# Six even units instead of four computed in two parts along k, with the bias turned through the modulation's banks

## The diff under test

Six units are made in two parts, in six banks: units 4 and 5 of the order take the banks `big` 2 and 3, with the hidden state as the stationary operand. Six half-unit passes of k blocks 0 to 3 come ahead of the column gathers of the upper half, where there were four. The normed x of k blocks 4 to 7 is copied out of `big` 2 and 3 into SBUF by ScalarE first (`y_kept`). VectorE splits the third pair's low part after upper tile 4. The constants and bias rows are loaded ahead of the fifth and sixth pair of halves, and the wait for the last upper tile stands before them on the queue. The bias is turned through two banks of `aux`, two matmuls behind each of the last four half units. The 24 further tiles are given out from unit 2 on.

```diff
-EVEN_TILES = (0, 2, 2, 2, 2, 2, 2, 2, 2, 2, 2, 1, 1, 1, 1, 0)
-HALVED = 4
+EVEN_TILES = (0, 0, 2, 2, 2, 2, 2, 2, 2, 2, 2, 2, 2, 1, 1, 0)
+HALVED = 6
...
-        halved_bank = [acc[:, 0], acc[:, 1], big[:, 0], big[:, 1]]
+        halved_bank = [acc[:, 0], acc[:, 1], big[:, 0], big[:, 1], big[:, 2], big[:, 3]]
...
-        lower_gain = sem("lower_gain")
+        lower_gain, y_kept = sem("lower_gain"), sem("y_kept")
...
             def load_halves(n):
+                if n >= RAW:
+                    sp.wait_ge(s_lo, 2 * (n - RAW + 1))
                 for part in (0, 1):
-                    u, k = EVEN[2 * (n % 2) + part], KT // 2 * (n // 2)
-                    dst = w_raw[:, n, part * UNIT // 2:(part + 1) * UNIT // 2].rearrange("p (k n) -> p k n", k=KT // 2)
+                    u, k = EVEN[2 * (n % 3) + part], KT // 2 * (n // 3)
+                    dst = w_raw[:, n % RAW, part * UNIT // 2:(part + 1) * UNIT // 2].rearrange("p (k n) -> p k n", k=KT // 2)
-                    sp.dma_start(dst, src).then_inc(w_landed[n] if n else first_landed[part], 16)
+                    sp.dma_start(dst, src).then_inc(w_landed[n % RAW] if n else first_landed[part], 16)
...
+            sp.dma_start(consts[:, C_HMEAN:C_DIST], consts_in[:, C_HMEAN:C_DIST]).then_inc(s_const, 16)
+            sp.wait_ge(ada_used, ADA1)
+            bias_rows(0)
+            bias_rows(1)
+            load_halves(4)
+            load_halves(5)
-                if p == 4:
-                    sp.dma_start(consts[:, C_HMEAN:C_DIST], consts_in[:, C_HMEAN:C_DIST]).then_inc(s_const, 16)
-                    sp.wait_ge(ada_used, ADA1)
-                    bias_rows(0)
-                    bias_rows(1)
...
             def scale_x(first, last):
-                    act.wait_ge(y_ready, k // 2 + 1)
-                    nc.scalar.activation(work[:, k, :], big[:, k // 2, (k % 2) * T:(k % 2 + 1) * T], ACT.Copy,
+                    act.wait_ge(*((y_ready, k // 2 + 1) if k < 4 else (y_kept, 2)))
+                    y = big[:, k // 2, (k % 2) * T:(k % 2 + 1) * T] if k < 4 else work[:, k, :]
+                    nc.scalar.activation(work[:, k, :], y, ACT.Copy,
             def shift_x(first, last):
...
             shift_x(2, 4)
             split_hi(0, 1)
+            for b in (2, 3):
+                act.wait_ge(y_ready, b + 1)
+                nc.scalar.activation(work[:, 2 * b:2 * b + 2, :].rearrange("p k t -> p (k t)"), big[:, b, :],
+                                     ACT.Copy).then_inc(y_kept, 1)
             split_hi(0, 2)
+            split_hi(0, 3, (0,))
             act.wait_ge(gain_ready, 1)
             scale_x(4, 6)
             shift_x(4, 6)
+            split_hi(0, 3, (1,))
             scale_x(6, KT)
...
                 elif p >= HALVED // 2:
+                    act.wait_ge(y_kept, 2)
                     for part in (0, 1):
                         q = 2 * (p - HALVED // 2) + part
-                if p:
+                if p >= 2:
                 if p == 2:
...
             take_scale(0, lower_gain)
+            split_lo(0, 0, (0,))
-            split_lo(0, 0, (0,))
             first_lo(0, KT // 2)
             first_tile(0, 1, upper_landed, KT)
...
             split_lo(0, 1)
                 first_tile(k, 1, upper_landed, KT + k)
-            split_lo(0, 2, (0,))
+                if k == 4:
+                    split_lo(0, 2)
             take_scale(1, gain_ready)
-            split_lo(0, 2, (1,))
+            split_lo(0, 3, (0,))
-            first_lo(KT // 2, KT)
+            first_lo(KT // 2, KT // 2 + 2)
+            split_lo(0, 3, (1,))
+            first_lo(KT // 2 + 2, KT)
...
-                    dve.tensor_tensor(nbias[:, b], big[:, b % 4, 0:6 * GRID_W].rearrange("p (e c) -> p e c", c=GRID_W), mask,
+                    dve.tensor_tensor(nbias[:, b], aux[:, b % 2, 0:6 * GRID_W].rearrange("p (e c) -> p e c", c=GRID_W), mask,
             def attend_shift(p):
...
-                if p and p + SPLIT < N_EI and p + SPLIT not in BETWEEN:
+                if p >= 2 and p + SPLIT < N_EI and p + SPLIT not in BETWEEN:
...
             def half_unit(n, part):
-                q, k0 = 2 * (n % 2) + part, KT // 2 * (n // 2)
+                q, k0 = 2 * (n % 3) + part, KT // 2 * (n // 3)
                 for k in range(k0, k0 + KT // 2):
-                    for g in (0, 1):
-                        at0 = part * UNIT // 2 + (k - k0) * 256 + g * P
-                        cols = slice(at0, at0 + P)
+                    at0 = part * UNIT // 2 + (k - k0) * 256
+                    for t in range(TT) if q >= 4 else ():
+                        ins = three(halved_bank[q][:, t * T:(t + 1) * T],
+                                    (w_hi[:, n % SPLIT, at0:at0 + T], w_lo[:, n % SPLIT, at0:at0 + T]),
+                                    (h_hi[:, k, t * P:(t + 1) * P], h_lo[:, k, t * P:(t + 1) * P]), k == 0 and t == 0,
+                                    k == KT - 1, swap=True)
+                    for g in (0, 1) if q < 4 else ():
+                        cols = slice(at0 + g * P, at0 + (g + 1) * P)
...
             half_unit(1, 0)
             half_unit(1, 1)
+            pe.wait_ge(y_kept, 2)
+            half_unit(2, 0)
+            half_unit(2, 1)
             pe.wait_ge(scale_ready, 1)
             columns_of(KT, range(4, KT), aux[:, 1]).then_inc(scale_gathered, 1)
             columns_of(0, range(4, KT), aux[:, 0]).then_inc(mod_gathered, 1)
-            for n in (2, 3):
-                for part in (0, 1):
-                    half_unit(n, part)
             def turn_bias(first, last):
-                    if b >= 4:
-                        pe.wait_ge(bias_kept, b - 3)
+                    if b >= 2:
+                        pe.wait_ge(bias_kept, b - 1)
-                    pe.matmul(big[:, b % 4, 0:6 * GRID_W], consts[:, C_FLIP:C_FLIP + P], windows, start=True,
+                    pe.matmul(aux[:, b % 2, 0:6 * GRID_W], consts[:, C_FLIP:C_FLIP + P], windows, start=True,
             def score_even(p):
-                if p:
-                    pe.wait_ge(scores_read, 2 * p)
+                pe.wait_ge(*((scores_read, 2 * p) if p else (z_evicted, HALVED)))
...
-            def first_bias():
-                pe.wait_ge(s_const, 16)
-                pe.wait_ge(s_bias, 16 * 2)
-                pe.wait_ge(z_evicted, HALVED)
-                turn_bias(0, 4)
-            def second_bias():
-                turn_bias(4, NA_HEADS)
+            half_unit(3, 0)
+            half_unit(3, 1)
+            half_unit(4, 0)
+            pe.wait_ge(mod_ready, 1)
+            pe.wait_ge(s_const, 16)
+            pe.wait_ge(s_bias, 16 * 2)
+            turn_bias(0, 2)
+            half_unit(4, 1)
+            turn_bias(2, 4)
+            half_unit(5, 0)
+            turn_bias(4, 6)
+            half_unit(5, 1)
+            turn_bias(6, NA_HEADS)
-                if p == NA_AT:
-                    pe.wait_ge(bias_kept, NA_HEADS)
-                if p == HALVED:
-                    beside = (first_bias,)
-                if p == HALVED + 1:
-                    beside = (second_bias,)
```

## The program it belongs to

```python
c_act = jax.nn.silu(c)
mod = c_act @ ada_w[l] + ada_b[l]                       # (1024) x (1024, 6144)
sh1, sc1, g1, sh2, sc2, g2 = jnp.split(mod[:, None, :], 6, axis=-1)
h = _rmsnorm(x, norm_mix_g[l]) * (1.0 + sc1) + sh1
z = h @ even_w_in[e]                                    # (256, 1024) x (1024, 4096)
o_a = _hgrn2(z[..., :5 * A_WIDTH], lower_bounds[e], hgrn_norm_g[e])
q_b, k_b, v_b = jnp.split(z[..., 5 * A_WIDTH:], 3, axis=-1)
...
o_b = _neighbourhood_attention(q_b, k_b, v_b, na_rpb[e])  # scores + bias from na_rpb
```

## Baseline

| | before |
|---|---|
| median of 3 runs | 780.85 us (779.52 to 784.93) |
| profiled execution | 786.82 us, span 785.2 us |
| TensorE, matmuls busy | 746.2 us, 95% |
| VectorE busy | 570.6 us, 73% |
| ScalarE busy | 428.5 us, 55% |
| chain that ended last | TensorE 78%, VectorE 7%, DMA 5%, ScalarE 3% |
| DMA, mean over the span | 218 GB/s |

### One profiled run, no edit

How to read it: one execution, slowest core, us unless ns; L and a number is a source line. 1 busy time by engine, 2 the same in 40 slices (tenths; PEclk the granted TensorE clock), 3 DMA queues, 4 the chain that set the end, 5 groups by cost and what they waited for, 6 DMA issues and landing times.

```text
span 785.2 us, 16708 instructions
## 1 busy us (share of the span) xinstructions
PE 746.2 (95%) x6637; PEld 722.8 (92%) x6637; DVE 570.6 (73%) x779; ACT 428.5 (55%) x682; POOL 70.4 (9%) x94
## 2 busy tenths in 40 slices
PE   3889999999899999999989999999989999999997
PEld 3888789888899999999989998998989999999997
DVE  3867887996789998776475879877377787876342
ACT  4453689614557667553254565556455666655332
POOL 3011110002001100001010009000004000000001
PEclk9989999999899999999989999999999999999999
DMA  8999778803579999578648987762157787855501
GB/s 312 370 308 363 261 236 272 274 3 113 155 215 285 285 295 291 184 259 285 215 148 253 325 285 235 244 213 81 32 160 212 217 231 217 246 181 194 196 17 54
DMA packets 163441, 171.24 MB, mean 218 GB/s; under 512 B 5453, under 2 KB 142358, under 8 KB 163392
## 3 DMA queue, kind: packets, MB, share of 16 engines
q1 hardware_dynamic: 155584, 143.13, 58.4%
q0 software_dynamic: 7808, 27.43, 9.6%
HBM read 169.49 MB, written 1.05 MB: 217 GB/s over the span
## 4 chain that ended last, share of the span: by engine, by line
PE 78%; DVE 7%; DMA 5%; ACT 3%; SPq 3%; issue 2%; DVEq 0%
PE acc L1441 55%; PE big L1441 14%; DMA ada_raw<-in_ada_w 5%; DVE w_lo L960 3%; SPq L357 2%; ACT w_hi L586 2%; SPq L372 1%; PE big L1906 1%; PE aux L1556 1%; DVE qk L343 1%; DVE mod_acc L973 1%; PE aux L1929 1%; PE acc L1556 1%; PE big L1556 1%; PE aux L1676 1%
## 5 line engine op out<-in xcount | busy, mean ns | idle before, releaser
L1441 PE MATMUL acc<-h_hi,w_hi 128*128 128x256 f32 x1184 | 337.5, 285 | 13.0 <-DVE h_lo L1015 6.1
L1441 PE MATMUL acc<-h_lo,w_hi 128*128 128x256 f32 x1184 | 333.7, 282 | 0.0
L1441 PE MATMUL acc<-h_hi,w_lo 128*128 128x256 f32 x1184 | 333.5, 282 | 0.0
L960 DVE TENSOR_TENSOR w_lo<-w_raw,w_hi 128x1024 fp32r<-128x1024 f32 x220 | 268.7, 1246 | 81.3 <-ACT w_hi L586 81.3
L586 ACT ACTIVATE w_hi<-w_raw 128x1024 fp32r<-128x1024 f32 x220 | 224.6, 1050 | 96.5 <-PE acc L1441 81.1
L1441 PEld LDWEIGHTS acc<-h_hi,w_hi 128*128 128x128 f32 x1184 | 227.5, 192 | 16.3 <-issue 10.1
L1441 PEld LDWEIGHTS acc<-h_hi,w_lo 128*128 128x128 f32 x1184 | 228.5, 193 | 0.0
L1441 PEld LDWEIGHTS acc<-h_lo,w_hi 128*128 128x128 f32 x1184 | 227.1, 192 | 0.0
L1441 PE MATMUL big<-hid_hi,w_hi 128*128 (+1 forms) x308 | 86.2, 280 | 0.0
L1441 PE MATMUL big<-hid_lo,w_hi 128*128 (+1 forms) x308 | 85.7, 278 | 0.0
L1441 PE MATMUL big<-hid_hi,w_lo 128*128 (+1 forms) x308 | 85.7, 278 | 0.0
(11 more groups left out here) (260 smaller groups left out, 965.7 us busy)
## 6 DMA issues: line engine op xcount, KB each, us to landing
w_raw<-in_ffn_w_up SPq DMA_DIRECT2D x88, 512.0 KB, 5.0
ada_raw<-in_ada_w POOLq DMA_DIRECT2D x52, 512.0 KB, 5.5
w_raw<-in_ffn_w_down SPq DMA_DIRECT2D x44, 512.0 KB, 4.1
w_raw<-in_odd_w_in SPq DMA_DIRECT2D x40, 512.0 KB, 5.9
w_raw<-in_even_w_in SPq DMA_DIRECT2D x32, 512.0 KB, 9.6
ada_raw<-in_ada_w SPq DMA_DIRECT2D x24, 512.0 KB, 4.9
ada_first<-in_ada_w SPq DMA_DIRECT2D x12, 512.0 KB, 10.1
w_raw<-in_even_w_out SPq DMA_DIRECT2D x8, 512.0 KB, 4.5
```

The lines of the kernel that those rows point to most:

```text
L960: dve.tensor_tensor(w_lo[:, n % SPLIT, part], w_raw[:, n % RAW, part], w_hi[:, n % SPLIT, part].bitcast(F32), ALU.subtract).then_inc(s_lo, ...
L1441: ins = pe.matmul(dst, lhsT, rhs, start=start and n == 0, stop=stop and n == 2, skip_group_check=True)
```

## Expected

It took TensorE to be the bound around the change, behind upper adaLN tiles, weight loads and VectorE's splits. A ceiling of some 7.5 us less 4.5 gave 3.0 us saved: 777.9 us, range 774.3 to 783.0.

## Measured

Slower: a run takes 1.4% more time than it did.

The changed kernel takes 792.92 us in the median of 10 runs (786.65 to 801.62), the kernel before 780.62 us beside it (778.61 to 791.18). The ratio is 1.0138, 95% interval 1.0091 to 1.0185: slower by 1.4%, where 777.9 us in a range of 774.3 to 783.0 had been forecast. The ratio leaves out executions over 1.5% above the fastest of their kernel, so it is not the quotient of the medians. One execution of each kernel was traced; it took 786.82 us before and 800.84 after.

The account below looks back on a forecast made before the run.

Parts of the forecast that it names:

- The gap that the change fills: TensorE from 39.09 to 45.80, some 5.2 us idle in 6.71; two half units, 5.6 us of matmuls, move in.
- the forecast's sum: Ceiling 5.2 + 1.5 + 0.8, some 7.5 us, less 4.5 us for later scale and shift, low clock and fifth-pair wait: 3.0 saved.
- the half clock's 1.5: Behind the gap, 15 matmuls 0.21 us apart instead of 0.11 cost 1.5 us; the next half unit may pay it again.
- The delay of scale and shift: VectorE splits the third unit's weights before the last three upper tiles, so scale and shift come about 2 us later.
- The wait for the fifth pair: Fifth pair of halves, issued only after the last upper tile and behind the bias rows: 1 us of wait allowed.
- The way to the other side: Rival: fifth pair lands at 62.86, units and bias end near 81 instead of 75.56, 786 us; slower by over 1%: 0.05.
- a second wait: Besides the late landing, needed for a loss over 1%, which was given 0.05; its place was not named.
- It stays in the total: Behind this stage TensorE bounds the kernel, so the 3.0 us saved stays in the total: 777.9 us.

## Looking back

### Why the prediction was wrong

The main cause of the slower time is that the fifth pair of half units lands late. Its load was moved behind a wait for the last upper tile of the modulation and behind the bias rows; TensorE idles 5.58 us for it, and then makes its first 24 matmuls in 4.83 us, most of them at half clock, where the next 24 take 3.02. With that load alone put ahead of the wait, the first attention score came 6.5 us earlier, the recurrence 5.8 us, and the kernel took 782.80 us, 1.0005 of the kernel before (0.9963 to 1.0046), where the changed kernel stands at 1.0138 (1.0091 to 1.0185). The times alone would not show this: with the old list of modulation tiles alone put back, the ratio fell to 1.0036, though in the trace the first score, the recurrence and the end of layer 0's mixer all came later than in the changed kernel.

- **The gap that the change fills.** It was said that TensorE idles some 5.2 us while the upper half of the modulation arrives, and that two half units, 5.6 us of matmuls, would move there. They did, from 39.55 to 45.28. Of the forecast's sum, 3.2 us belong to this gap (5.2 of idle time less 2 still waited, the half clock's 1.5 cancelling); the trace had 2.0 us at the end of the fourth pair (58.34 to 56.33). The delay of scale and shift was forecast at 2 us and was 3.4 us (45.80 to 49.17). VectorE waits 1.68 us for the high part of the weights and splits for 2.36 us, all ahead of the last three tiles, so the last tile is done some 2.8 us later, at 44.7; then the column gathers wait on TensorE for the half units that were moved forward, until 45.28. The half clock behind the gap stayed, as forecast.
- **The wait for the fifth pair: the step that failed.** "I allow 1 us of wait for it" was mis-sized: 5.58 us of idle TensorE and 1.8 us of half clock (4.83 less 3.02) are 7.4 us. Two things were left out of that term. The early split of the third pair, put down to scale and shift only, also holds up the wait on the load queue, to 44.71 from 41.94; with that split moved behind the tiles, the wait ended at 41.13, the fifth pair was split 3.8 us earlier, and TensorE, which got there 4.1 us later, did not wait for it. And the queue stands nearly empty meanwhile: 24 GB/s from 42 to 44 us, against 353 before. The change's own gain adds to it. In the kernel before, with the same load put in the same place and nothing else, TensorE idled 0.76 us only, from 59.1 to 59.86; in the changed kernel it asks 2.6 us earlier and is served 2.2 us later, at 62.07.
- **The bias rows and the wait.** With the fifth pair loaded ahead of the bias rows, still behind the wait, it was split at 54.91 and not at 59.70, but the first score came only 2.2 us earlier; with it ahead of the wait as well, another 4.3 us. So the wait on the queue is the larger part of the loss and the bias rows are the smaller one. The Trainium skill's page "DMA: Bandwidth & Descriptors" states in "Queues, rings and completion order" that each DMA engine takes the descriptors of a ring in order. The traces agree: behind the bias rows the pair is split at 59.70, ahead of them at 54.91.
- **The way to the other side.** The rival of the forecast named just this: the fifth pair lands with the first load behind the bias rows, at 62.86, and the time is 786 us. The mechanism came; the pair was split at 59.70. Slower by over 1% was given a chance of 0.05, on the ground that it needs a second wait.
- **"It stays in the total."** It was said that behind this stage TensorE bounds the kernel, so that a difference there stays. The second wait was there, and the sum had no term for it: that the further modulation tiles are given out later was put at nothing. With the tiles given out one unit later, the chain between the attention and the recurrence runs through three tile transfers of 5.6 to 5.8 us, and the stage takes 42.6 us, not 40.6. With the old list it took 40.7. That list is not free either: with it alone put back, the fifth pair was split at 62.84 and the first score came 3.1 us later than in the changed kernel.

The trace thus places 6.9 us at the recurrence, 7.6 us at the end of layer 0's mixer, and the lowest executions differ by 8.0 us (778.61, 786.65). The medians differ by 12.3 us. The rest lies in later stages, in code that the change does not touch. In the two traced executions, 14.0 us apart, it is 6.2 us in the FFN of layer 0 (194.5 us before, 200.7 after, the matmuls of the latter at the wider spacing), and 0.2 us in all that follows. Whether the change has any part in it stays open.

### What to carry to other kernels

When work is pulled forward into a gap, check its inputs' place in the load queue against the new time at which they are asked for, and follow every wait that stands ahead of them to the engine that ends it: an operation put earlier on that engine delays the queue, too. A wait on a load queue costs all transfers behind it, so loads that do not need it belong ahead of it. And a list that spreads side work over units sets what shares the DMA engines at its first and at its last units; moving it by one unit can cost at the one end what it saves at the other (here 2.0 us behind the attention, 3.1 us ahead of it). Where executions of one kernel differ by as much as the change is worth, points in a trace tell more than the median.

### What the runs showed of the hardware

- Back-to-back matmuls of one form (128x256, each with its own weight load) ran at one of two spacings for whole stages, starts about 113 or 118 ns apart, at a granted clock of 1.00 in both. In the FFN of layer 0 the kernel before made 878 matmuls in 100 us, the changed kernel 854 of the same program, each busy all the time. In the traced executions this is 6.2 us between the rstd spread behind the mixer of layer 0 and that in layer 1 (582.0 - 207.7 = 374.3 us before, 595.9 - 215.3 = 380.6 after). The spacing is not fixed for an execution: in the FFN of layer 1 the kernel before had the wider one (852 matmuls in 100 us), and the kernel before with the late load, which had the wider one in layer 0, had the closer one there (885). Among the eight traced kernels two ran wide in the FFN of layer 0 and four in that of layer 1. The changed kernel with its fifth pair first had the closer spacing in both, so it does not follow the edit in an evident way; what sets it is open. First the stretch of layer 0 before, then after, then that of layer 1 before, then before with the late load:

```profile
300.00:400.00 100.00, 99.99 (x878) 99.01 (x876) 65.49 (x83) 49.44 (x68) 7.17 (x12) 1.00 0.72 245
```

```profile
300.00:400.00 100.00, 100.00 (x854) 99.63 (x853) 70.42 (x84) 50.83 (x68) 5.28 (x10) 1.00 0.69 231
```

```profile
600.00:700.00 100.00, 100.00 (x852) 100.00 (x850) 79.01 (x114) 63.73 (x97) 3.18 (x6) 1.00 0.77 226
```

```profile
600.00:700.00 100.00, 100.00 (x885) 100.00 (x884) 80.00 (x118) 66.71 (x100) 11.23 (x16) 1.00 0.80 234
```

- The granted clock fell to 0.50, which is 1.2 of 2.4 GHz, in the idle 5.58 us. Behind it matmuls of the same form started 0.21 us apart from 62.45 to 66.3 and 0.11 us apart from there, with the clock back at 1.00 from 68 us on. The Trainium skill's page "TensorE: Matmul & The Clock Gate" states in "Part 1: The HAM clock gate" that the slow state is the default and activity releases it; by this rule a gap in which the clock falls is paid twice, and the trace agrees, with 5.6 us of idle time and 1.8 us behind it.
